# Recurrence chain in both directions at once, the first output projection as whole fp32 products, and low halves on VectorE in two layers

## Chip, cores and metric

One NeuronCore of a Trainium2 chip runs the whole program. The metric is device time in microseconds of one execution, as the median of several runs.

## What is computed

The reference runs two transformer blocks over 256 tokens of 1024 features in fp32. The first block mixes tokens by three mixers side by side (a recurrence in two directions, neighbourhood attention, a gated convolution), projects their 1024 joined columns with `w_out`, and then runs a layer of selected experts. The second block has four layers, each with two feed-forward parts and an attention. Cut to what the change touches:

```python
def wkv_scan(state0, r, kk, v, decay, b, k, reverse):
    def step(S, inp):
        r_t, kk_t, v_t, w_t, b_t, k_t = inp
        sa = jnp.einsum('bhij,bhj->bhi', S, kk_t)
        S = S * w_t[:, :, None, :] - sa[..., None] * b_t[:, :, None, :] + v_t[..., None] * k_t[:, :, None, :]
        return S, jnp.einsum('bhij,bhj->bhi', S, r_t)
    return lax.scan(step, state0, (r, kk, v, decay, b, k), reverse=reverse)

# rwkv_mixer: four heads of 64, 256 context tokens and then 256 own tokens, once forwards and once backwards
    for d, reverse in enumerate((False, True)):
        ctx_state, y_c = wkv_scan(state0, *c_common, *c_dirs[d], reverse=reverse)
        _, y_l = wkv_scan(ctx_state, *l_common, *l_dirs[d], reverse=reverse)
    out_l = rwkv_output(ys_l[0] + ys_l[1], pl[0], pl[1], pl[2], pl[5], g_up, r_k, lnx_g)

# token_mixing, and first_block behind it
    yl = jnp.concatenate([y_rw_l, y_na_l, y_sc_l], axis=-1) @ w_out
    xl = xl + g1 * yl

# stick_breaking_mixer and diff_attention_mixer: the second block's layers 1 and 2
    q, k, v = jnp.split(h @ w_in, 3, axis=-1)
```

## The kernel before

Everything is written by hand as a row of blocks. In a block each engine has its own instruction list, engines wait for each other by semaphores, and a barrier of all engines ends the block. All weights come as one stream of items, 1024 rows by 256 columns (1 MB each), through a ring of six slots (`core.ring`, filled by SyncE in `issue_w`); a slot is loaded again once `w_used` says that its item has been read.

**Two kinds of product.** Where the text says "whole", TensorE multiplies fp32 by fp32 (two records in the trace for each product). Everywhere else a matrix is split: ScalarE rounds an item to a high half (`split_hi`, L199), VectorE or GpSimd subtracts it to make the low half (`split_lo`, L204), the activations are split in the same way, and TensorE makes three passes (`in_three`, L286 to L288).

**The chain, `rw_chain_stage`.** The 512 steps of the recurrence are gathered into eight chunks of 64 tokens (`NCH`). A tile stage ahead of it has made, for each chunk, direction and head, a 64x64 map `psi`, an offset `gamma` and a decay `p_end`. A chain step multiplies the state by `psi` on TensorE (L2551), adds `gamma` (VectorE, L2574) and multiplies by `p_end` (VectorE, L2577). Direction 0 lies in partitions 0 to 63 and direction 1 in 64 to 127 of the same tiles. Each direction has its own semaphores, its own four products, its own two VectorE operations and its own PSUM bank:

```python
for n in range(1, NCH):
    for d in range(2):
        pe.wait_ge(kept[d].sem, kept[d].at(n))
        for h in range(RW_H):
            last = pe.matmul(core.ps[part(d), d, h * DH:(h + 1) * DH], rw.psi[part(d), n, h, :],
                             rw.state[part(d), n, h, :], start=True, stop=True)
        last.then_inc(moved[d].sem, 1)
```

Behind the last step TensorE makes the outputs of the four own chunks (L2559, 32 products) and VectorE adds them to `rw.y` (L2580).

**The output block, `rw_output_stage`.** ScalarE makes the gate's sigmoid, TensorE two gate products (L2625). VectorE normalizes `rw.y` in some fifteen operations, the last of them times the gate (L2656). TensorE transposes the result (L2631) and ScalarE copies it into columns 0 and 1 of `outT` (L2618). Columns 2 to 7 of `outT` come from the other mixers and have been there since before the recurrence.

**The first output projection, `out_projection`** is a block of its own behind that (called in `first_block`, L3508). ScalarE and VectorE split `outT` (L1079, L1089), ScalarE and GpSimd split the four items of `w_out`, and TensorE makes 4 items x 2 token tiles x 8 row blocks x 3 passes = 192 products. The next stage, `mixed_stage`, begins with VectorE at L3008.

**Projections of the second block's layers 1 and 2, `projections`,** called by `stick_stage` and `diff_stage`: twelve items, three passes each, the results copied alternately by ScalarE (even units) and VectorE (odd units). GpSimd makes the low halves of eleven items (three are ready beforehand, and two belong to what follows). Without `beside` GpSimd has that work, with it VectorE.

## Time and profile before

| | us |
|---|---|
| runs (three), median | 3455.42 |
| runs, lowest and highest | 3451.01 and 3456.6 |
| the profiled execution | 3451.66 |
| its span, on which all rows below count | 3449.4 |
| chain: first to last VectorE operation | 416.73 to 436.49 |
| output block, up to ScalarE's copy into `outT` | 437.00 to 448.01 |
| first output projection, up to TensorE's last product | 448.28 to 481.56 |
| projections of layer 1 (stick) | 1994.2 to 2054.83 |
| projections of layer 2 (diff) | 2541.9 to 2602.56 |

A row of a timeline gives the start, the length, the engine, the line of the kernel, the operation, what is written and what is read, how many instructions are merged in it, and in brackets how long the engine stood idle before and what ended that. PE is TensorE, PEld its weight loads, DVE VectorE, ACT ScalarE, POOL GpSimd, SP SyncE. A name with a q is an engine's queue, mostly a barrier.

### The profile page before, as it was taken

What the parts mean: (1) busy time and instruction counts of PE and PEld (TensorE: products, weight loads), DVE (VectorE), ACT (ScalarE), POOL (GpSimd) and SP (SyncE); (2) the same over time, 40 slices, a digit from 0 to 9 for tenths busy, and PEclk for the clock granted to TensorE, in tenths of its full rate; (3) what the DMA queues carried; (4) which work ended last, traced back from release to release, by engine and by line L of the source; (5) the groups of instructions that cost most, each with busy time, mean ns of one, the idle gap of its engine ahead of it and who ended that gap; (6) DMA issues with size and microseconds to landing.
All of it is one profiled execution on the core that took longest, in us unless ns stands there. A gap on an engine that the chain in (4) does not pass through costs nothing. (4 is left out here: it accounts for less than half of the span.)

```text
span 3449.4 us, 48268 instructions
## 1 busy us (share of the span) xinstructions
PE 2970.2 (86%) x18879; PEld 2376.9 (69%) x18879; DVE 2497.8 (72%) x4429; ACT 1334.8 (39%) x2189; POOL 503.8 (15%) x307
## 2 busy tenths in 40 slices
PE   7976865666655599989999998999998999999999
PEld 4856753222211188978888887888887888888887
DVE  3677738889999788676878726888835886567655
ACT  1042111111111154465454545445445545455643
POOL 1010024555555300000000050000041000000000
PEclk9998877787877799999999999999998999999999
DMA  8932328999999976524859631958652774553253
GB/s 350 384 136 110 114 80 358 410 403 410 415 411 409 400 312 264 202 75 191 350 187 371 225 148 50 380 225 338 264 197 80 311 268 183 184 196 123 83 186 122
DMA packets 122952, 853.93 MB, mean 248 GB/s; under 512 B 17412, under 2 KB 18436, under 8 KB 20868
## 3 DMA queue, kind: packets, MB, share of 16 engines
q1 hardware_dynamic: 85604, 582.56, 43.8%
q0 software_dynamic: 36864, 268.45, 19.1%
q8 instruction: 128, 2.10, 0.2%
q14 instruction: 68, 0.56, 0.1%
q10 hardware_dynamic: 288, 0.26, 0.0%
HBM read 850.11 MB, written 1.11 MB: 247 GB/s over the span
## 5 line engine op out<-in xcount | busy, mean ns | idle before, releaser
L204 DVE TENSOR_TENSOR w_lo<-w_ring,w_hi 128x2048 fp32r<-128x2048 f32 x297 | 678.9, 2288 | 296.1 <-ACT w_hi L199 295.9
L700 PE MATMUL ps<-h_pair,w_hi 128*128 128x512 f32 x2560 | 889.8, 397 | 2.6 <-PEq L1047 1.3
L199 ACT ACTIVATE w_hi<-w_ring 128x2048 fp32r<-128x2048 f32 x330 | 630.5, 1913 | 377.7 <-PE ps L288 291.0
L704 PE MATMUL ps<-h_pair,w_lo 128*128 128x256 f32 x2560 | 665.8, 281 | 0.0
L700 PEld LDWEIGHTS ps<-h_pair,w_hi 128*128 128x128 f32 x2560 | 464.3, 188 | 93.0 <-issue 4.0
L704 PEld LDWEIGHTS ps<-h_pair,w_lo 128*128 128x128 f32 x2560 | 483.1, 189 | 29.2
L3211 PE MATMUL ps<-expert_rows,expert_diag 128*128 128x512 f32 x412 | 283.1, 824 | 215.5 <-ACT expert_diag L3255 215.5
L272 DVE CUSTOM_DVE_ANT_0 a_ring<-a_ring,cond_row 128x1024 f32<-128x1024 f32 x288 | 341.0, 1235 | 63.3 <-DMA a_ring<-in_t_stream 61.0
L3211 PEld LDWEIGHTS ps<-expert_rows,expert_diag 128*128 128x128 f32 x412 | 89.7, 240 | 386.3 <-ACT expert_diag L3255 313.8
L204 POOL TENSOR_TENSOR w_lo<-w_ring,w_hi 128x2048 fp32r<-128x2048 f32 x26 | 120.3, 4641 | 1512.4 <-ACT w_hi L199 1512.4
L3164 POOL DMA_INDIRECT expert_rows<-in_experts,expert_idx x206 | 277.6, 1348 | 302.6 <-DVE expert_sum L3367 171.0
L3351 DVE CUSTOM_DVE_ANT_0 expert_rows<-expert_rows,h 128x1024 f32<-128x1024 f32 x206 | 246.8, 1220 | 54.1 <-DMA expert_rows<-in_experts,expert_idx 53.9
L286 PE MATMUL ps<-w_hi,hid_hi 128*128 128x512 f32 x704 | 278.5, 396 | 4.6 <-DVE hid_lo L842 4.6
L288 PE MATMUL ps<-w_hi,hid_lo 128*128 128x512 f32 x704 | 276.6, 393 | 0.0
L287 PE MATMUL ps<-w_lo,hid_hi 128*128 128x512 f32 x704 | 274.3, 390 | 0.0
L286 PE MATMUL ps<-h_pair,w_hi 128*128 128x256 f32 x768 | 219.1, 285 | 7.8 <-DVE h_pair L490 4.2
L287 PE MATMUL ps<-h_pair,w_hi 128*128 128x256 f32 x768 | 217.3, 283 | 0.0
L288 PE MATMUL ps<-h_pair,w_lo 128*128 128x256 f32 x768 | 217.3, 283 | 0.0
L3238 ACT ACTIVATE expert_coef<-expert_dot 128x2 f32<-128x2 f32 x128 | 26.0, 203 | 467.9 <-DVE expert_dot L3351 467.9
L286 PE MATMUL ps<-w_hi,h_pair 128*128 128x256 f32 x544 | 156.7, 288 | 18.5 <-POOL w_lo L204 9.5
L286 PEld LDWEIGHTS ps<-h_pair,w_hi 128*128 128x128 f32 x768 | 147.3, 192 | 13.7 <-DVE h_pair L490 9.1
L287 PE MATMUL ps<-w_lo,h_pair 128*128 128x256 f32 x544 | 155.7, 286 | 0.0
(474 smaller groups left out, 5005.0 us busy)
## 6 DMA issues: line engine op xcount, KB each, us to landing
w_ring<-in_w_stream SPq DMA_DIRECT2D x376, 1024.0 KB, 4.9
a_ring<-in_a_stream SPq DMA_DIRECT2D x108, 1024.0 KB, 8.4
a_ring<-in_t_stream SPq DMA_DIRECT2D x36, 1024.0 KB, 10.0
a_ring<-in_m_stream SPq DMA_DIRECT2D x8, 1024.0 KB, 7.0
alibi<-in_alibi SPq DMA_DIRECT2D x3, 2048.0 KB, 7.7
cond_row<-in_cond_row SPq DMA_DIRECT2D x8, 512.0 KB, 3.9
expert_rows<-in_experts,expert_idx POOLq DMA_INDIRECT x206, 11.8
gates<-mod_rows SPq DMA_DIRECT2D x3, 1024.0 KB, 5.8
```

The costliest lines, as they stand in the source:

```text
L199: act.activation(self.w_halves(n)[0], self.w_item(n), ACT.Copy).then_inc(self.hi_made, 1)
L204: pool.tensor_tensor(self.w_halves(n)[1], self.w_item(n), self.w_halves(n)[0], ALU.subtract).then_inc(self.lo_made, 1)
L272: last = dve.tensor_tensor_reduce(rows, rows, cond_row, 1.0, 0.0, ALU.mult, ALU.add, cols[:, b:b + 1])
L286: pe.matmul(out, stationary[0], moving[0], start=start, stop=False)
L287: pe.matmul(out, stationary[0], moving[1], start=False, stop=False)
L288: return pe.matmul(out, stationary[1], moving[0], start=False, stop=stop)
L700: both = lambda: pe.matmul(core.ps[:, bank, :], w_hi[:, k, cols], core.h_pair[:, :, k, :], start=k == 0, stop=k == KD - 1)
L704: pe.matmul(core.ps[:, bank, 0:T], w_lo[:, k, cols], core.h_split[0][:, k, :], start=False, stop=False)
L3164: pool.indirect_dma_start(rows(slot), None, core.io["experts"], bass.IndirectOffsetOnAxis(ap=idx[:, n // UNIT, at:at + 1], axis=0)).then_i ...
L3211: last = pe.matmul(core.y[:, 2 * t + half, :], diag[:, b % G_BATCHES, n % PER_BATCH, :], rows(n % G_SLOTS)[:, D + half * BANK:D + (half + ...
L3238: act.activation(coef[:, b % G_BATCHES, :], dot[:, b % G_BATCHES, :], ACT.Gelu_apprx_tanh).then_inc(acts.sem, 1)
L3351: last = dve.tensor_tensor_reduce(u, u, core.h2[:, tile_of(n), :], 1.0, 0.0, ALU.mult, ALU.add, dot[:, b % G_BATCHES, e:e + 1])
```

## The change

It does three things.

The chain takes both directions in one step: eight products behind one wait, alternating between the directions, both in PSUM bank 0, and one addition and one multiplication over all 128 partitions. The last step (the state behind the last chunk, which nobody reads) is left out. The own chunks' output products no longer follow the chain but stand in the steps 4 to 7, and steps 1 to 3 have one product of the output projection each.

The first output projection is made of whole fp32 products, 64 of them (`out_product`), in the chain (3) and in the output block (61): 22 behind the gate products, the four transposes, 23 more, and then the 16 that need columns 0 and 1 of `outT`. The separate block, its splitting, and its call are gone. SyncE's loads of the next four items move into the output block, and the two small transposes for `mod_turned` use bank 2 instead of bank 4.

In `stick_stage` and `diff_stage` the call of `projections` gets a `beside` that does nothing, which moves the low halves from GpSimd to VectorE.

```diff
-        projections(core, 12, units, tables=[(n.after[:], "after")], led=LEAD)
+        projections(core, 12, units, tables=[(n.after[:], "after")], led=LEAD, beside=lambda eng, u, copied: None)
...
         projections(core, 12, units, tables=[(core.alibi[:], "alibi")], led=LEAD,
+                    beside=lambda eng, u, copied: None,
...
+OUT_ITEMS = D // WN
+OUT_EARLY = [(n, t, k) for n in range(OUT_ITEMS) for t in range(TT) for k in range(2, KD)]
+OUT_IN_CHAIN = 3
+OUT_BEHIND_GATE = 22
+
+
+def out_product(core, pe, outT, first, n, t, k):
+
+    return pe.matmul(core.y[:, 2 * t + n // 2, (n % 2) * WN:(n % 2 + 1) * WN], outT[:, k, t * P:(t + 1) * P],
+                     core.w_item(first + n)[:, k, :], start=(k == 2 and n % 2 == 0), stop=(k == 1 and n % 2 == 1))
...
+            for n in range(OUT_ITEMS):
+                core.w_wait(pe, first + n)
+            early = iter(OUT_EARLY[:OUT_IN_CHAIN])
             for n in range(1, NCH):
-                for d in range(2):
-                    pe.wait_ge(kept[d].sem, kept[d].at(n))
+                pe.wait_ge(kept.sem, kept.at(n))
+                if n < NCH - 1:
                     for h in range(RW_H):
-                        last = pe.matmul(core.ps[part(d), d, h * DH:(h + 1) * DH], rw.psi[part(d), n, h, :],
-                                         rw.state[part(d), n, h, :], start=True, stop=True)
-                    last.then_inc(moved[d].sem, 1)
-            for d in range(2):
-                for x in range(TT):
-                    for c in range(2):
-                        n = place_of(TT + x, c, d)
-                        for h in range(RW_H):
-                            last = pe.matmul(
-                                core.ps[c * CHUNK:(c + 1) * CHUNK, 2 + d, x * RW_W + h * DH:x * RW_W + (h + 1) * DH],
-                                rw.qT[part(d), x, h, c * CHUNK:(c + 1) * CHUNK], rw.state[part(d), n, h, :],
-                                start=True, stop=True)
-                last.then_inc(y_done.sem, 1)
+                        for d in range(2):
+                            last = pe.matmul(core.ps[part(d), 0, h * DH:(h + 1) * DH], rw.psi[part(d), n, h, :],
+                                             rw.state[part(d), n, h, :], start=True, stop=True)
+                    last.then_inc(moved.sem, 1)
+                if n < NCH // 2:
+                    out_product(core, pe, outT, first, *next(early))
+                    continue
+                if n == NCH // 2:
+                    pe.wait_ge(kept_rows.sem, kept_rows.at(2))
+                for h in range(RW_H):
+                    for d in range(2):
+                        x, c = chunk_at(n, d)
+                        last = pe.matmul(
+                            core.ps[c * CHUNK:(c + 1) * CHUNK, 2 + d, x * RW_W + h * DH:x * RW_W + (h + 1) * DH],
+                            rw.qT[part(d), x, h, c * CHUNK:(c + 1) * CHUNK], rw.state[part(d), n, h, :],
+                            start=True, stop=True)
+            last.then_inc(y_done.sem, 1)
...
-            for n in range(NCH):
-                for d in range(2):
-                    new = rw.state[part(d), n + 1, :, :]
-                    end = wide(rw.p_end[part(d), n, :], DH)
-                    src = rw.gamma[part(d), n, :, :]
-                    if n:
-                        dve.wait_ge(moved[d].sem, moved[d].at(n))
-                        core.dve_steps.done(dve, dve.tensor_tensor(
-                            new, heads(core.ps[part(d), d, 0:RW_W]), src, ALU.add))
-                        src = new
-                    dve.tensor_tensor(new, src, end, ALU.mult).then_inc(kept[d].sem, 1)
+            for n in range(NCH - 1):
+                new, src = rw.state[:, n + 1, :, :], rw.gamma[:, n, :, :]
+                if n:
+                    dve.wait_ge(moved.sem, moved.at(n))
+                    core.dve_steps.done(dve, dve.tensor_tensor(new, heads(core.ps[:, 0, 0:RW_W]), src, ALU.add))
+                    src = new
+                dve.tensor_tensor(new, src, wide(rw.p_end[:, n, :], DH), ALU.mult).then_inc(kept.sem, 1)
+            dve.wait_ge(y_done.sem, y_done.at(1))
...
+        @block.sync
+        def _(sp):
+            core.issue_w(sp, OUT_ITEMS)
...
+            behind = OUT_IN_CHAIN + OUT_BEHIND_GATE
+            for product in OUT_EARLY[OUT_IN_CHAIN:behind]:
+                out_product(core, pe, outT, first, *product)
             pe.wait_ge(done.sem, done.at(1))
             for k in range(2):
                 for x in range(TT):
                     last = pe.transpose(core.ps[:, 1, k * T + x * P:k * T + (x + 1) * P],
                                         rw.y[:, x, k * P:(k + 1) * P], core.ident[:])
             last.then_inc(turned.sem, 1)
+            for product in OUT_EARLY[behind:]:
+                out_product(core, pe, outT, first, *product)
+            pe.wait_ge(kept.sem, kept.at(1))
+            for n in range(OUT_ITEMS):
+                for t in range(TT):
+                    for k in range(2):
+                        last = out_product(core, pe, outT, first, n, t, k)
+                last.then_inc(core.w_used, 1)
...
-        with ExitStack() as s0:
-            core.start_splits(s0)
-            out_projection(core, core.hT, ahead=0)
```

How the change moves instructions shows at three places. First TensorE in the chain's steps. Before, `state_kept0` and `state_kept1` are the directions' own semaphores, and `rw_qT` belongs to the output products:

```order
L2551 MATMUL ps<-state,psi 64x64 [waits state_kept0]
L2551 MATMUL ps<-state,psi 64x64 x3
L2551 MATMUL ps<-state,psi 64x64 [waits state_kept1]
L2551 MATMUL ps<-state,psi 64x64 x3
L2559 MATMUL ps<-state,rw_qT 64x64 x32
```

The same place now, from the third step to the end (`w_ring,hT` is a product of the output projection; `hT` is the name under which `outT` is kept):

```order
L2574 MATMUL ps<-state,psi 64x64 [waits state_kept]
L2574 MATMUL ps<-state,psi 64x64 x7
L2525 MATMUL ps<-w_ring,hT 128x256
L2574 MATMUL ps<-state,psi 64x64 [waits state_kept]
L2574 MATMUL ps<-state,psi 64x64 x7
L2585 MATMUL ps<-state,rw_qT 64x64 [waits mod_chunk_rows]
L2585 MATMUL ps<-state,rw_qT 64x64 x7
```

Two waits a step have become one, and the 32 products from the end stand eight by eight behind the steps.

Second TensorE in the output block and behind it, before:

```order
L2625 MATMUL ps<-g_up,gT 128x256 [waits rw_consts,rw_gate]
L2625 MATMUL ps<-g_up,gT 128x256
L2631 MATMUL ps<-identity,rw_y 128x128 [waits rw_done]
L2631 MATMUL ps<-identity,rw_y 128x128 x3
L2600 UNCONDITIONAL_BRANCH
L1055 UNCONDITIONAL_BRANCH [waits barrier_Pool_Activation_PE_DVE_SP_release]
L286 MATMUL ps<-w_hi,h_pair 128x256 [waits rw_consts,w_lo_made]
```

and now:

```order
L2653 MATMUL ps<-g_up,gT 128x256 [waits rw_consts,rw_gate]
L2653 MATMUL ps<-g_up,gT 128x256
L2525 MATMUL ps<-w_ring,hT 128x256 x22
L2662 MATMUL ps<-identity,rw_y 128x128 [waits rw_done]
L2662 MATMUL ps<-identity,rw_y 128x128 x3
L2525 MATMUL ps<-w_ring,hT 128x256 x23
L2525 MATMUL ps<-w_ring,hT 128x256 [waits rw_out_kept]
```

The products stand around the transposes, with no barrier and no wait for halves in between.

Third VectorE in the projections of layer 1, before:

```order
L976 UNCONDITIONAL_BRANCH [waits barrier_Pool_Activation_PE_DVE_SP_release]
L280 TENSOR_SCALAR qT<-ps 128x512 [waits w_used] x2
L280 TENSOR_SCALAR kT<-ps 128x512 [waits w_used] x2
L280 TENSOR_SCALAR v<-ps 128x2x256 [waits w_used] x2
L917 UNCONDITIONAL_BRANCH
```

and now:

```order
L976 UNCONDITIONAL_BRANCH [waits barrier_Pool_Activation_PE_DVE_SP_release]
L204 TENSOR_TENSOR w_lo<-w_ring,w_hi 128x2048 [waits w_hi_made]
L280 TENSOR_SCALAR qT<-ps 128x512 [waits w_used]
L204 TENSOR_TENSOR w_lo<-w_ring,w_hi 128x2048 [waits w_hi_made] x2
L280 TENSOR_SCALAR qT<-ps 128x512 [waits w_used]
L204 TENSOR_TENSOR w_lo<-w_ring,w_hi 128x2048 [waits w_hi_made] x2
L280 TENSOR_SCALAR kT<-ps 128x512 [waits w_used]
```

One subtraction stands ahead of the first copy, and two ahead of each later one.

## Rows read from the trace of the kernel before

**Rows 1.** The page's busy time, share of the span and instructions, TensorE.

```profile
PE 2970.2 (86%) x18879; PEld 2376.9 (69%) x18879; DVE 2497.8 (72%) x4429; ACT 1334.8 (39%) x2189; POOL 503.8 (15%) x307
```

**Rows 2.** Busy time by stretch: stretch, length, each engine's, PEclk, DMA share, GB/s.

```profile
416.70:431.20 14.50, 13.93 (x112) 12.23 (x113) 11.30 (x27) 0.42 (x2) 0.00 (x0) 0.50 0.39 148
...
436.50:448.00 11.50, 3.19 (x8) 1.89 (x8) 8.72 (x15) 3.78 (x5) 0.00 (x0) 0.50 0.00 0
448.00:456.90 8.90, 0.00 (x0) 0.00 (x0) 2.50 (x4) 7.60 (x8) 4.55 (x2) 0.50 0.00 0
456.90:460.00 3.10, 3.09 (x14) 3.10 (x15) 0.00 (x0) 0.00 (x0) 3.10 (x1) 0.50 0.03 5
460.00:481.60 21.60, 21.55 (x180) 21.35 (x178) 0.00 (x0) 1.92 (x1) 10.66 (x3) 1.00 0.42 146
...
500.40:504.40 4.00, 3.99 (x10) 3.19 (x11) 1.76 (x1) 0.00 (x0) 0.00 (x0) 0.50 0.79 258
```

**Rows 3.** Timeline of VectorE and TensorE in the chain.

```profile
416.00 0.42 DVE L2403 TENSOR_TENSOR rw_y<-rw_y,ps 128x256 f32<-128x256 f32 x1
...
416.73 0.87 DVE L2577 TENSOR_TENSOR state<-gamma,p_end 64x256 f32<-64x256 f32 x2 [0.30 <-PEq L2273]
...
417.24 1.60 PE L2551 MATMUL ps<-state,psi 64*64 64x64 f32 x16
...
418.39 0.42 DVE L2574 TENSOR_TENSOR state<-ps,gamma 64x256 f32<-64x256 f32 x1 [0.80 <-PE ps L2551]
...
419.32 2.44 PE L2551 MATMUL ps<-state,psi 64*64 64x64 f32 x17 [0.47 <-DVE state L2577]
...
435.80 0.69 DVE L2580 TENSOR_TENSOR rw_y<-rw_y,ps 128x512 f32<-128x512 f32 x1 [1.33 <-PE ps L2559]
```

**Rows 4.** Timeline of TensorE in the tile stage, products in pairs.

```profile
400.98 3.11 PE L2432 MATMUL ps<-gates 64*64 64x64 f32 x96 [0.25 <-DVE gates L2373]
```

**Rows 5.** Timeline of TensorE in the output block and the first output projection.

```profile
438.76 2.08 PE L2625 MATMUL ps<-g_up,gT 128*128 128x256 f32 x4 [3.07 <-ACT gT L2614]
446.26 1.11 PE L2631 MATMUL ps<-identity,rw_y 128*128 128x128 f32 x4 [5.42 <-DVE rw_y L2656]
456.91 0.58 PE L286 MATMUL ps<-w_hi,h_pair 128*128 128x256 f32 x1 [9.53 <-POOL w_lo L204]
...
481.28 0.28 PE L288 MATMUL ps<-w_hi,h_pair 128*128 128x256 f32 x1
```

**Rows 6.** Timeline of TensorE in the expert layer's first projections, whole fp32.

```profile
500.41 9.11 PE L3180 MATMUL ps<-hT,w_ring 128*128 128x256 f32 x32 [0.93 <-PEq L2996]
...
511.21 7.07 PE L3180 MATMUL ps<-hT,w_ring 128*128 128x256 f32 x32
```

**Rows 7.** Timeline of SyncE before the chain, and of VectorE behind the projection.

```profile
398.73 7.05 SPq L183 DMA_DIRECT2D w_ring<-in_w_stream  x2
...
482.36 2.87 DVE L3008 TENSOR_TENSOR gated<-ps,rows 128x512 f32<-128x512 f32 x4 [30.92 <-PEq L1047]
```

**Rows 8.** The page's costliest group: the low half on VectorE.

```profile
L204 DVE TENSOR_TENSOR w_lo<-w_ring,w_hi 128x2048 fp32r<-128x2048 f32 x297 | 678.9, 2288 | 296.1 <-ACT w_hi L199 295.9
```

**Rows 9.** Waits in layer 1's projections: total us, times, longest.

```profile
PEld ps L286 <- POOL w_lo L204: 1.3, 1, 1.3
```

**Rows 10.** Timeline of the projections' first and last pieces, layer 1, then 2.

```profile
1996.71 9.22 POOL L204 TENSOR_TENSOR w_lo<-w_ring,w_hi 128x2048 fp32r<-128x2048 f32 x2 [822.48 <-ACT w_hi L199]
...
2050.23 4.60 POOL L204 TENSOR_TENSOR w_lo<-w_ring,w_hi 128x2048 fp32r<-128x2048 f32 x1 [1.52 <-ACT w_hi L199]
2053.52 0.69 DVE L280 TENSOR_SCALAR v<-ps 128x512 f32<-128x512 f32 x1 [10.82 <-PE ps L288]
2055.15 1.28 ACT L1220 ACT_TABLE_LOAD   x1 [4.99 <-PEq L917]
...
2597.96 4.60 POOL L204 TENSOR_TENSOR w_lo<-w_ring,w_hi 128x2048 fp32r<-128x2048 f32 x1 [1.52 <-ACT w_hi L199]
2601.24 0.69 DVE L280 TENSOR_SCALAR v<-ps 128x512 f32<-128x512 f32 x1 [10.83 <-PE ps L288]
```

More of the change, by code:

```diff
@@ L2057, in place_of, with chunk_at @@
     return NCH // 2 * (t // TT) + (NCH // 2 - 1 - n if d else n)
+def chunk_at(n, d):
+    m = n - NCH // 2
+    return divmod(NCH // 2 - 1 - m if d else m, 2)
 RW_CONSTS = 16 * 8
@@ L2507, in rw_tile_stage, with rw_chain_stage @@
             w[n][d].passed(count)
-def rw_chain_stage(core, rw, m):
+OUT_ITEMS = D // WN
[5 more added lines that the diff above has]
+                     core.w_item(first + n)[:, k, :], start=(k == 2 and n % 2 == 0), stop=(k == 1 and n % 2 == 1))
+def rw_chain_stage(core, rw, m, outT):
     nc = core.nc
-    moved = [core.semaphore_of(f"state_moved{d}") for d in range(2)]
-    kept = [core.semaphore_of(f"state_kept{d}") for d in range(2)]
+    first = core.w_taken
+    moved, kept = core.semaphore_of("state_moved"), core.semaphore_of("state_kept")
     y_done = core.semaphore_of("rw_y_done")
@@ L2537, in _ @@
             act.wait_ge(chunks.sem, chunks.at(1))
-            act.activation(m.turned[:, 0, :], core.y[0:in_rest, 0, 0:P], ACT.Copy).then_inc(kept_rows.sem, 1)
-            act.activation(m.turned[0:in_all - in_rest, 1, :], core.y[0:in_all - in_rest, 0, P:2 * P],
+            act.activation(m.turned[:, 0, :], core.ps[0:in_rest, 2, 0:P], ACT.Copy).then_inc(kept_rows.sem, 1)
+            act.activation(m.turned[0:in_all - in_rest, 1, :], core.ps[0:in_all - in_rest, 2, P:2 * P],
                            ACT.Copy).then_inc(kept_rows.sem, 1)
@@ L2543, in _ @@
         def _(pe):
-            pe.transpose(core.y[0:in_rest, 0, 0:P], m.cols[:].rearrange("p v k -> p (v k)"), core.ident[:])
-            pe.transpose(core.y[0:in_all - in_rest, 0, P:2 * P], core.gate_cols[:].rearrange("p v k -> p (v k)"),
-                         core.ident[:]).then_inc(chunks.sem, 1)
+            pe.transpose(core.ps[0:in_rest, 2, 0:P], m.cols[:].rearrange("p v k -> p (v k)"), core.ident[:])
+            pe.transpose(core.ps[0:in_all - in_rest, 2, P:2 * P],
+                         core.gate_cols[:].rearrange("p v k -> p (v k)"), core.ident[:]).then_inc(chunks.sem, 1)
@@ L2578, in _ @@
+            dve.wait_ge(y_done.sem, y_done.at(1))
             for d in range(2):
-                dve.wait_ge(y_done.sem, y_done.at(d + 1))
                 core.dve_steps.done(dve, dve.tensor_tensor(
                     rw.y[:], rw.y[:], core.ps[:, 2 + d, :].rearrange("p (t n) -> p t n", t=TT), ALU.add))
-    for d in range(2):
-        moved[d].passed(NCH - 1)
-        kept[d].passed(NCH)
-    y_done.passed(2)
+    moved.passed(NCH - 2)
+    kept.passed(NCH - 1)
+    y_done.passed(1)
     chunks.passed(1)
@@ L2597, in rw_output_stage @@
     done, turned = core.semaphore_of("rw_done"), core.semaphore_of("rw_turned")
+    kept = core.semaphore_of("rw_out_kept")
+    first = core.w_taken
     consts = core.semaphore_of("rw_consts")
@@ L2617, in _ @@
             act.wait_ge(turned.sem, turned.at(1))
-            act.activation(outT[:, 0:2, :], core.ps[:, 1, :].rearrange("p (k n) -> p k n", k=2), ACT.Copy)
+            act.activation(outT[:, 0:2, :], core.ps[:, 1, :].rearrange("p (k n) -> p k n", k=2),
+                           ACT.Copy).then_inc(kept.sem, 1)
         @block.tensor
@@ L2657, in _ @@
                               ALU.mult).then_inc(done.sem, 1)
-    for x in (gate, gates, var, root, done, turned):
+    for x in (gate, gates, var, root, done, turned, kept):
         x.passed(1)
@@ L2985, in recurrent_mixer @@
             rw_tile_stage(core, rw, a, t, mods, room)
-        rw_chain_stage(core, rw, m)
+        rw_chain_stage(core, rw, m, outT)
         rw_output_stage(core, rw, a, outT)
```

## Prediction

> **What bounds the kernel now.** I read the page first, for the share of each engine [rows 1]: TensorE is busy for 86% of the span, so the kernel as a whole is a TensorE kernel, and time is to be had only where TensorE stands still or does work that need not be done. Then I cut the end of the recurrence into stretches [rows 2]. From 448.0 to 456.9 us TensorE does nothing at all, while ScalarE and GpSimd make the halves of the first output weights; before that, from 436.5 to 448.0, it is busy for 3.19 of 11.5 us. Those are the 20 us in which the output projection could have been running. Third comes the timeline of the chain [rows 3]: there TensorE is called busy for 13.93 of 14.5 us [rows 2], yet its rows only answer VectorE's. The loop of one direction is what sets the pace: products start at 417.24, the addition follows at 418.39, a multiplication, and the next products start at 419.32. That is 2.08 us for a step, 1.15 of it on TensorE. Two directions need four VectorE operations of some 0.45 us in that time, 1.8 us, so VectorE is nearly, but not quite, the bound. Last come the waits of the two attention projections [rows 8 to 10].
>
> The profiled execution took 3451.66 us, 3.76 less than the median of the three runs (3455.42). Sums below are made against the profiled one, and the saving is then taken off the median.
>
> **The change part by part.**
>
> *The chain.* VectorE loses half of its operations: one over 128 partitions takes the place of two over 64. A row of that shape, 128x256 with one input from PSUM, took 0.42 us, as long as one over 64 partitions [rows 3]. TensorE now gets eight small products behind one wait, alternating between directions, which use different halves of rows and columns of the array. Do such pairs run side by side? In the tile stage 96 records of such pairs took 3.11 us, 0.032 us each [rows 4]. One after another they would cost about 0.055 (a 128x256 record at the same clock is spaced 7.07/32 = 0.221, and these are a quarter as wide [rows 6]), 5.3 us in all. So they do, and eight cost what four did: the loop stays 1.15 + two operations + hand-overs = 2.08 us. What is saved is length: six such steps instead of seven, the last state no longer waited on, and the output products, which now follow the last step in a row, spread into the steps. Worked out: products of step 1 start at 417.24 as now, those of step 7 at 417.24 + 6 x 2.08 = 429.72; they take 1.15, then two additions of 0.69 with a gap of 0.04, end 432.29. Now the last addition ends at 435.80 + 0.69 = 436.49 [rows 3]. That is 4.2 us. Between the issue of one step's products (eight times 0.11 at the low clock, 0.86) and the next step's 1.2 us are free on TensorE; a step's own output products (0.86) or one early projection product (0.88, twice the 0.442 below) fit. For three steps with little room I take 0.1 off: **4.1 us**. The lower bound is pairs that take turns: 0.88 more in each of seven products, 6.2 us, which leaves -2.0 us; the upper one is the full clock from the start (the clock here is 0.50 [rows 2]): 0.43 less in each of seven, 7.2 us.
>
> The Trainium skill, TensorEngine Tiling (Array Packing), section Restrictions and Gotchas, speaks against this: it says that different row tiles cannot access the same PSUM bank at once, and the change puts both directions into bank 0 where they had a bank each. By that rule the chain would come out at the lower bound, -2.0 us instead of 4.1. The tile stage's rows do not agree: those pairs, too, write two halves of one bank.
>
> *The output projection.* Removed: the splitting of outT and of four weight items (ScalarE, GpSimd, VectorE), a block of its own with its barrier, and 192 products in three passes. Added: 64 whole fp32 products. These are not cheaper: 16 took 7.07 us at full clock, 0.442 each [rows 6], against three passes spaced 0.12 (180 records in 21.6 us [rows 2]), 0.36. So 5.2 us are lost on TensorE, and the gain is all in the start. The first ready moment is behind the gate products at 438.76 instead of 456.91 [rows 5]. From there TensorE has two gate products and 61 others in a row (three lie in the chain): 63 x 0.442 = 27.85 us. The four transposes come between (1.11 at the low clock [rows 5], 0.5 at the full one). Does the queue stall there? 22 products stand ahead of them and last until some 450 us even at full clock; the transposes' input is ready at 446.26 now [rows 5], so they wait for nothing, and the 23 products behind them (10 us) hide ScalarE's copy. The weights lie in the ring long before, since the last loads were issued by 405.8 [rows 7]. The four loads that follow are now issued in the last 5 us, where they used to be spread; their first reader is the third head's projection, which stands behind the one at 511.21 [rows 6], so nobody waits. What remains is the clock. After a pause such a stream starts at the low one: it rose after 3.1 us at 460.0, and after 4.0 us at 504.4 [rows 2, 6]. Four microseconds at half speed lose 2.0. With 0.3 for the last product to drain: 438.76 + 27.85 + 0.5 + 2.0 + 0.3 = 469.4, against 481.28 + 0.28 = 481.56 [rows 5]: **12.1 us**. Bounds: 2.0 more where the clock is full at once; with it low throughout, 14.3 us slower (below). VectorE's next operation stood 0.8 us behind TensorE's last product [rows 7] and will again. Behind it everything, the expert gathers too, follows that end, so the saving is kept.
>
> *Low halves on VectorE, in two layers' projections.* Eleven subtractions each move from GpSimd (4.6 us) to VectorE (2.29 [rows 8]). Only the first and the last matter. The first item's half is made from 1996.71 to 2001.3 on GpSimd, and TensorE waited 1.3 us for it [rows 9, 10]; on VectorE it ends at 1999.0, 1.0 us ahead of the need. At the end GpSimd finishes at 2050.23 + 4.60 = 2054.83 and the next block follows 0.3 us behind; VectorE's last copy ended at 2053.52 + 0.69 = 2054.21, so 0.62 are free [rows 10]. VectorE's copies now queue behind subtractions that wait for ScalarE, but TensorE reuses a bank only eight units later, and the 25 us of new work are spread over a block of 61. The second layer's rows read the same: 2602.56 against 2601.93 [rows 10]. Twice 1.92: **3.8 us**; the bounds are 0 (VectorE becomes the last one) and 3.8.
>
> **Sum:** 4.1 + 12.1 + 3.8 = 20.0 us. 3451.66 becomes 3431.7, and the median 3455.42 becomes **3435.4**.
>
> **The rivals.**
>
> *A. The pairs take turns in the chain.* One shared bank, or products whose weights wait for each other. For it: the chain now has a bank for each direction. Against: the pairs of the tile stage [rows 4]. 20.0 - 6.1 = 13.9 saved, 3441.5 us.
>
> *B. The clock is full from the chain on.* For it: TensorE gets denser, with pairs and full-width products in the steps, and the tile stage ran at the full one. Against: today's chain kept 0.50 although it was 13.93 of 14.5 us busy [rows 2]. Chain 3.0 more, output 2.0 more: 25.0 saved, 3430.4.
>
> *C. Slower: the clock stays low through the output block.* Then 63 products cost 0.884 each, 55.7 us, with 1.11 and 0.3 the end is at 495.9, 14.3 us later than now; less the chain and the projections that is 6.4 us slower, 3461.8. It decides once some 40 us more are spent at the low clock than the four of the sum. For it: fp32 streams have started low, and the chain never rose in 14.5 us. Against: both streams of full-width products rose within 4.0 us.
>
> *D. VectorE makes the halves but the projections are no shorter*, since its copy and its subtraction meet at the end of each block: the change would not do there what it says. For it: the order puts the last two subtractions ahead of the last copy. Against: its input is ready 3 us before that copy is due. 16.2 saved, 3439.2.
>
> **How the numbers follow.** My forecast has 0.70, A 0.08, B 0.12, C 0.05, D 0.05. Runs of the kernel before lie from 4.4 below to 1.2 above their median, which a median of new runs can share. So the range goes from B less 2.5 to A and 2.0: 3428 to 3443.5; it leaves out C and the tails. This kernel can be told from no change from about 0.2% on, 6.9 us: C alone lies near or beyond that on the slow side, and I split it. Faster 0.95, same 0.02, slower 0.03.
>
> **What would show each step.** Chain: additions and multiplications over 128x256, steps 2.1 us apart, 15.6 us from first multiplication to last addition (A: steps near 3.0; B: near 1.7 and a clock over 0.5). Output: no GpSimd subtraction, TensorE busy from the gate products to the end in one piece of about 31 us with no wait at the transposes, and a clock that rises within some 4 us. Projections: no wait of TensorE on the first half, 59 us a block instead of 61. Wrong above all would be a clock that does not rise, or a stretch behind 482 us that gets longer by what the others gave.

## The result and the profile after

The changed kernel takes 3430.99 us (median of four runs, 3427.99 to 3435.20) where the kernel before, beside it, took 3455.60: a ratio of 0.993, with an interval of 0.9916 to 0.9943. That is 24.6 us faster. A second measurement gave 0.9938 (0.9918 to 0.9959, 3433.45 against 3457.46). The forecast was 3435.4, a saving of 20.0. The profiled execution took 3429.53, with a span of 3427.7: 22.1 less than the one before.

By stage, in the profiled executions:

| stage | before, us | after, us | saved | forecast |
|---|---|---|---|---|
| chain, first multiplication to end of the last addition | 19.76 | 14.21 | 5.55 | 4.1 |
| from there to the mixed stage's first VectorE operation | 45.87 | 32.50 | 13.37 | 12.1 |
| projections of layer 1, first copy to ScalarE's table load that opens the next block | 60.92 | 59.16 | 1.76 | 1.9 |
| projections of layer 2, the same | 60.91 | 58.85 | 2.06 | 1.9 |
| sum | | | 22.7 | 20.0 |

Stages whose code is the same in both (the expert layer, the attentions of the second block) differ by up to some 3.5 us either way between the two traces. The expert layer's first 32 records, for instance, took 9.11 us before [rows 6] and 7.14 now, as the clock rose ahead of them. The spans differ by 21.7, which is 1.0 less than the sum of the four rows. One part of that does not look like chance: the attention and its output projection behind the projections of layer 2, unchanged too, got longer (see the low halves below).

The page's busy times, to be read against [rows 1]:

```profile
PE 2959.3 (86%) x18799; PEld 2368.9 (69%) x18799; DVE 2539.5 (74%) x4430; ACT 1325.2 (39%) x2181; POOL 384.2 (11%) x281
```

GpSimd is 119.6 us less busy and VectorE 41.7 us more (22 low halves at 2.29 add 50, and other work of its own has gone): work has moved between engines that set no end. TensorE's busy time is 11 us less.

The chain and the output block by stretch (stretch, length, busy time of PE, PEld, DVE, ACT and POOL with counts, granted clock, DMA share, GB/s), against [rows 2]:

```profile
415.60:421.60 6.00, 5.95 (x54) 3.95 (x54) 2.12 (x5) 0.42 (x2) 0.00 (x0) 0.50 0.43 173
421.60:429.90 8.30, 4.71 (x118) 3.70 (x114) 4.77 (x10) 0.00 (x0) 0.00 (x0) 1.00 0.32 134
429.90:435.20 5.30, 3.06 (x7) 2.52 (x8) 4.55 (x9) 3.19 (x4) 0.00 (x0) 0.68 0.00 0
435.20:461.60 26.40, 26.36 (x124) 22.81 (x122) 4.18 (x7) 0.60 (x1) 0.00 (x0) 1.00 0.16 56
```

The column to look at is the clock. The chain, at 0.50 over its whole length before, is at 0.50 for six microseconds only, and then at 1.00. It falls again ahead of the gate products, while VectorE normalizes, and rises at 435.2.

The timeline of VectorE and TensorE in the chain, against [rows 3]:

```profile
415.65 0.42 DVE L2599 TENSOR_TENSOR state<-gamma,p_end 128x256 f32<-128x256 f32 x1 [0.30 <-PEq L2280]
...
416.22 1.12 PE L2574 MATMUL ps<-state,psi 64*64 64x64 f32 x16
417.27 1.22 PE L2525 MATMUL ps<-w_ring,hT 128*128 128x256 f32 x2
...
417.37 0.42 DVE L2597 TENSOR_TENSOR state<-ps,gamma 128x256 f32<-128x256 f32 x1 [1.30 <-PE ps L2574]
...
419.58 0.42 DVE L2597 TENSOR_TENSOR state<-ps,gamma 128x256 f32<-128x256 f32 x1 [1.33 <-PE ps L2574]
...
422.72 0.68 PE L2574 MATMUL ps<-state,psi 64*64 64x64 f32 x16 [0.36 <-DVE state L2599]
423.44 0.42 DVE L2597 TENSOR_TENSOR state<-ps,gamma 128x256 f32<-128x256 f32 x1 [0.78 <-PE ps L2574]
425.11 0.42 DVE L2597 TENSOR_TENSOR state<-ps,gamma 128x256 f32<-128x256 f32 x1 [0.78 <-PE ps L2574]
...
428.45 1.41 DVE L2602 TENSOR_TENSOR rw_y<-rw_y,ps 128x512 f32<-128x512 f32 x2 [0.79 <-PE ps L2585]
```

From addition to addition a step takes 2.21 us at the low clock (417.37 to 419.58) and 1.67 at the full one (423.44 to 425.11). The eight products are done in 1.12 and 0.68 us. VectorE's wait for them is what shrinks, from 1.33 to 0.78.

The timeline of the output block, TensorE, ScalarE and VectorE, against [rows 5] and the VectorE row of [rows 7]:

```profile
432.14 2.07 PE L2653 MATMUL ps<-g_up,gT 128*128 128x256 f32 x4 [3.74 <-ACT gT L2641]
434.00 10.28 PE L2525 MATMUL ps<-w_ring,hT 128*128 128x256 f32 x44
444.12 0.60 PE L2662 MATMUL ps<-identity,rw_y 128*128 128x128 f32 x4
444.56 17.00 PE L2525 MATMUL ps<-w_ring,hT 128*128 128x256 f32 x78
...
444.75 0.60 ACT L2645 ACTIVATE hT<-ps 128x512 f32<-128x512 f32 x1 [10.83 <-PE ps L2662]
...
462.36 2.87 DVE L3047 TENSOR_TENSOR gated<-ps,rows 128x512 f32<-128x512 f32 x4 [22.78 <-PEq L2623]
```

TensorE has no idle time between 432.14 and 461.56. The transposes stand in the middle of that piece and wait for nothing, and ScalarE's copy (done at 445.35) is needed some 9 us later, by the last 16 of these products. The first operation behind the projection starts at 462.36, 20.0 us earlier than the 482.36 of [rows 7]; 1.1 us of that is the chain's own start, 415.65 instead of 416.73, with which the change has nothing to do.

The timeline of the projections' end in layer 1, VectorE and ScalarE, against [rows 10]:

```profile
1974.13 0.60 ACT L279 ACTIVATE qT<-ps 128x512 f32<-128x512 f32 x1 [7.91 <-PEq L630]
...
2028.69 2.29 DVE L204 TENSOR_TENSOR w_lo<-w_ring,w_hi 128x2048 fp32r<-128x2048 f32 x1 [3.89 <-ACT w_hi L199]
2032.02 0.69 DVE L280 TENSOR_SCALAR v<-ps 128x512 f32<-128x512 f32 x1 [1.04 <-PE ps L288]
2033.29 1.28 ACT L1220 ACT_TABLE_LOAD   x1 [4.63 <-PEq L917]
```

The last low half ends at 2030.98, and VectorE then stands idle for 1.04 us before its last copy. That copy ends the block (2032.71; the next block's table load follows 0.6 us later), where GpSimd ended it before. The wait for the first half [rows 9] is gone.

### The profile page after: what moved, and what is told of

Its sections match the earlier page's. It is cut to its first block and busy times, and to the rows that moved or that the text cites. A ratio compares the mean times of both kernels' runs of the same rounds, so it can differ in the third digit from the quotient of the medians.

```text
span 3427.7 us, 48060 instructions
## 1 busy us (share of the span) xinstructions
PE 2959.3 (86%) x18799; PEld 2368.9 (69%) x18799; DVE 2539.5 (74%) x4430; ACT 1325.2 (39%) x2181; POOL 384.2 (11%) x281
## 3 DMA queue, kind: packets, MB, share of 16 engines
q8 instruction: 127, 2.08, 0.2%
## 5 line engine op out<-in xcount | busy, mean ns | idle before, releaser
L204 DVE TENSOR_TENSOR w_lo<-w_ring,w_hi 128x2048 fp32r<-128x2048 f32 x319 | 729.3, 2288 | 362.2 <-ACT w_hi L199 362.2
L199 ACT ACTIVATE w_hi<-w_ring 128x2048 fp32r<-128x2048 f32 x326 | 623.0, 1913 | 371.8 <-PE ps L288 280.8
L286 PEld LDWEIGHTS ps<-w_hi,hid_hi 128*128 128x128 f32 x704 | 132.5, 188 | 33.1 <-DVE hid_lo L842 8.1
L288 PEld LDWEIGHTS ps<-w_hi,hid_lo 128*128 128x128 f32 x704 | 132.3, 188 | 30.4
L287 PEld LDWEIGHTS ps<-w_lo,hid_hi 128*128 128x128 f32 x704 | 132.2, 188 | 29.6
## 6 DMA issues: line engine op xcount, KB each, us to landing
expert_rows<-in_experts,expert_idx POOLq DMA_INDIRECT x206, 11.8
```

The source lines that it names most:

```text
L199: act.activation(self.w_halves(n)[0], self.w_item(n), ACT.Copy).then_inc(self.hi_made, 1)
L204: pool.tensor_tensor(self.w_halves(n)[1], self.w_item(n), self.w_halves(n)[0], ALU.subtract).then_inc(self.lo_made, 1)
L286: pe.matmul(out, stationary[0], moving[0], start=start, stop=False)
L287: pe.matmul(out, stationary[0], moving[1], start=False, stop=False)
L288: return pe.matmul(out, stationary[1], moving[0], start=False, stop=stop)
```

## The experiments

The open question was why the clock rose in the chain. The main theory (T) says that TensorE's full-width products among the small ones lift it. Its rival says that the pairs alone do, since they make the chain denser. Beside that, each part was run alone for its own share, and the forecast's cover, pairing and pieces were undone one at a time. Ratios are to the kernel before, measured beside each.

**The chain alone.** Of the change only the chain is kept. The three products in it are taken out, and the old output block and projection are back:

```diff
-                    out_product(core, pe, outT, first, *next(early))
...
+            out_projection(core, core.hT, ahead=0)
```

> Only the chain's part: both directions in one step, output products in the steps, no product of the output projection in the chain; the output block, the projection behind it and GpSimd's low halves are those of the kernel before. Theory T (the full-width products in steps 1 to 3 are what lifts TensorE's clock within the chain): the granted clock stays at 0.50 through the chain, all steps last 2.08 us, first multiplication to last addition 15.6 us instead of 19.8, 4.1 us saved in all. Rival R (the paired products themselves lift it): the first three steps last 2.08, the later ones 1.66, 14.0 us in all, some 5.7 saved. If pairs took turns, steps would be near 3.0 us.

Measured: 3450.89 us, ratio 0.998 (0.9965 to 0.9994). The chain took 15.29 us, 4.47 less than before. Its timeline, VectorE, and its windows:

```profile
417.53 0.42 DVE L2592 TENSOR_TENSOR state<-ps,gamma 128x256 f32<-128x256 f32 x1 [1.26 <-PE ps L2570]
...
419.63 0.42 DVE L2592 TENSOR_TENSOR state<-ps,gamma 128x256 f32<-128x256 f32 x1 [1.22 <-PE ps L2570]
...
428.06 0.42 DVE L2592 TENSOR_TENSOR state<-ps,gamma 128x256 f32<-128x256 f32 x1 [1.22 <-PE ps L2570]
```

```profile
421.00:426.00 5.00, 3.88 (x76) 3.50 (x74) 1.75 (x5) 0.00 (x0) 0.00 (x0) 0.50 0.78 324
426.00:431.00 5.00, 3.06 (x56) 2.54 (x52) 2.89 (x6) 0.00 (x0) 0.00 (x0) 0.72 0.00 0
```

Five steps of 2.11 us from the first addition to the last: without the full-width products the clock stays at 0.50 until 428.8, when the steps are over. Here the pairs alone did not lift it in time. This is the chain that the forecast described, with steps of 2.08. Only the last output products ran at the full clock; VectorE waited 0.78 us for them, 0.44 less than for the products of a step.

**The projection alone.** The old chain, the new output block, 25 products behind the gate:

```diff
-OUT_IN_CHAIN = 3
-OUT_BEHIND_GATE = 22
+OUT_IN_CHAIN = 0
+OUT_BEHIND_GATE = 25
```

> Only the projection's part: 64 whole fp32 products in the output block (25 behind the gate products, then the transposes, 23 more, and 16), none in the chain, which is the one of the kernel before. If the gain is the earlier start: gate products to last product about 30.9 us (three products more than in the changed kernel), TensorE in one piece, the next stage 12 to 13 us earlier as counted from the chain's end. Rival (the low clock is carried over from the chain, and in the changed kernel the chain's products shortened it): the clock stays at 0.50 for longer than the 3.1 us seen there and the saving drops to 10 us or less.

Measured: 3441.54 us, ratio 0.995 (0.9931 to 0.9969); chain end to mixed stage 34.43 us, 11.45 less than before. Its windows:

```profile
436.00:441.00 5.00, 2.74 (x7) 2.21 (x8) 4.27 (x8) 3.19 (x4) 0.00 (x0) 0.50 0.00 0
441.00:446.00 5.00, 5.00 (x21) 4.27 (x20) 4.46 (x8) 0.00 (x0) 0.00 (x0) 0.84 0.01 3
```

The gate products start at 438.26 and the clock is low until 442.6 (0.84 in the second window means 1.6 us at half): 4.4 us, where the changed kernel has 3.1. The stretch is 1.93 us longer than in the changed kernel. The three products that lie in the chain there are 1.3 of that (0.434 each, see below), and 1.3 us more at half the speed are the other 0.6. So the saving fell short of the 12 to 13 that were expected and above the 10 of the rival, whose mechanism, a longer low clock, shows with a part of its price.

**The low halves alone.** The kernel before with the two `beside` arguments:

```diff
-        projections(core, 12, units, tables=[(n.after[:], "after")], led=LEAD)
+        projections(core, 12, units, tables=[(n.after[:], "after")], led=LEAD, beside=lambda eng, u, copied: None)
```

> Only the low halves of layers 1 and 2 on VectorE. Theory: TensorE's wait on the first half (1.3 us) and GpSimd's tail (0.6 us) go in each, so from the end of the feed-forward part to the first operation behind the projections 1.9 us less in each layer, 3.8 in all. Rival (VectorE's copy and last subtraction meet): 1.3 or less in each. The total moves by about 0.1%, so the stretches in the trace decide.

Measured: 3452.43 us, ratio 0.9977 (0.9966 to 0.9989). The two blocks are 2.07 and 2.05 us shorter, 4.1 in all; in the changed kernel they are 3.8. The interval (3.8 to 11.8 us saved) is wider than the term, so the stage times decide.

They also show that the blocks' saving does not all arrive behind the layer. From the first copy to VectorE's first operation on the output projection's result (L425), layer 2 took 129.8 to 130.0 us in the three traces with the halves on GpSimd and 128.5 to 129.5 in the eight with them on VectorE: 0.7 less in the mean, not 2. In layer 1 it was 138.2 to 139.8 against 135.1 to 139.4, a difference of 0.9 in the mean that its spread hides. The place that shows in layer 2 is the output projection: its products ran at 0.50 for 2.9 us before (from 2648.54) and for 5.3 us in the changed kernel (from 2628.14). Why the clock rises later there is not shown.

**No projection products in the chain.** The changed kernel without the three:

```diff
-OUT_IN_CHAIN = 3
-OUT_BEHIND_GATE = 22
+OUT_IN_CHAIN = 0
+OUT_BEHIND_GATE = 25
...
-                    out_product(core, pe, outT, first, *next(early))
```

> The changed kernel with one piece undone: no product of the output projection stands in the chain's steps 1 to 3; they stand behind the gate products instead (25 there). Theory T (those three products lift the clock): the granted clock stays at 0.50 for most of the chain, the steps are 2.11 us as with the chain's part alone, the chain lasts 15.3 us instead of 14.2, and the output block is longer by the three products, 1.3 us. Rival: the clock rose at 421.6 by chance; then it rises again there, with steps of 1.66 behind it and a chain near 13.9 us, as its first steps are then 0.1 shorter.

Measured: 3434.42 us in its one run; the chain 14.88 us, the output stretch 33.97 (1.46 longer, of which the three products are 1.3). Its timeline, VectorE, and its windows:

```profile
424.10 0.42 DVE L2596 TENSOR_TENSOR state<-ps,gamma 128x256 f32<-128x256 f32 x1 [1.22 <-PE ps L2574]
...
426.20 0.42 DVE L2596 TENSOR_TENSOR state<-ps,gamma 128x256 f32<-128x256 f32 x1 [1.22 <-PE ps L2574]
...
427.86 0.42 DVE L2596 TENSOR_TENSOR state<-ps,gamma 128x256 f32<-128x256 f32 x1 [0.78 <-PE ps L2574]
```

```profile
421.00:426.00 5.00, 3.88 (x72) 3.51 (x74) 1.70 (x4) 0.00 (x0) 0.00 (x0) 0.50 0.76 318
426.00:431.00 5.00, 2.47 (x65) 2.01 (x58) 3.07 (x6) 0.00 (x0) 0.00 (x0) 0.93 0.00 0
```

Four steps of 2.10 us and one of 1.66: the clock rises at 426.7, 10.7 us after the chain's start, where it rose after 5.9 in the changed kernel and after 7.1 in its second measurement. The theory's direction holds, but its 15.3 was missed: a rise late in the chain came without full-width products too, with the steps that hold output products (32 records instead of 16) ahead of it. In the chain alone, with the same products, the clock rose only 12.9 us after the start.

The rival of chance can be held against all traces with these pairs. The clock is full ahead of the chain in each of them and falls near its start:

| kernel | three products | clock falls, us from the chain's start | rises | chain, us |
|---|---|---|---|---|
| changed kernel | yes | -0.9 | 5.9 | 14.21 |
| no cover at the transposes | yes | -0.9 | 6.0 | 14.22 |
| one more product in steps 4 to 6 | yes | -0.9 | 5.9 | 14.28 |
| changed kernel once more | yes | 0.2 | 7.1 | 14.29 |
| a fuller TensorE | yes | 0.5 | 3.9 | 13.68 |
| the chain alone | no | -0.7 | 12.9 | 15.29 |
| no products in the chain | no | 0.4 | 10.7 | 14.88 |

Up to the rise the five chains with the three products have the same instructions. The rise is up to 3 us apart from one execution to the next, but with the three products it came earlier in all five than in the two without, whether the clock fell ahead of the chain or in it. That speaks against chance, though only two traces stand on the side without.

**One direction after the other.** The same products as in the changed kernel, in another order:

```diff
-                    for h in range(RW_H):
-                        for d in range(2):
+                    for d in range(2):
+                        for h in range(RW_H):
```

> The changed kernel, but a step's eight chain products stand direction by direction (four, then four) instead of in pairs. Theory (pairs run side by side because neighbours use different parts of the array): the second four start late and a step is longer by up to 0.86 us at the low clock and 0.43 at the full one; if TensorE pulls them forward by some, by about half of that; the chain lasts 16 to 19 us instead of 14.2. Rival (the array overlaps them whatever the order): 14.2 us.

Measured: 3436.76 us in its one run; the chain 18.88 us. Its timeline, TensorE and VectorE, and its windows:

```profile
418.11 0.42 DVE L2597 TENSOR_TENSOR state<-ps,gamma 128x256 f32<-128x256 f32 x1 [1.75 <-PE ps L2574]
...
419.16 1.60 PE L2574 MATMUL ps<-state,psi 64*64 64x64 f32 x16
...
420.79 0.42 DVE L2597 TENSOR_TENSOR state<-ps,gamma 128x256 f32<-128x256 f32 x1 [1.80 <-PE ps L2574]
```

```profile
416.00:421.00 5.00, 5.00 (x37) 3.67 (x38) 1.41 (x4) 0.42 (x2) 0.00 (x0) 0.50 0.32 89
421.00:426.00 5.00, 5.00 (x42) 3.58 (x43) 1.49 (x4) 0.00 (x0) 0.00 (x0) 0.50 0.82 341
426.00:431.00 5.00, 4.40 (x67) 4.02 (x65) 1.70 (x4) 0.00 (x0) 0.00 (x0) 0.50 0.00 0
```

The 16 records take 1.60 us instead of 1.12, and a step 2.68 instead of 2.21, both at the low clock. So it is the alternating order that lets the pairs run side by side. The shared bank costs nothing that shows: the kernel before, with a bank for each direction and the same order as here, took the same 1.60 us [rows 3]. And the clock never rises in this chain, although the full-width products are there and TensorE is busy for ten microseconds without a gap. So in this one trace full-width products alone don't do it either: the early rise was seen only with the three products and the alternating pairs together.

**No cover at the transposes.** The 22 products stand behind the transposes:

```diff
-OUT_BEHIND_GATE = 22
+OUT_BEHIND_GATE = 0
```

> The changed kernel with the 22 products that stand behind the gate products moved behind the transposes. Theory (the gain of the projection is the start, not the kind of product): TensorE then stands idle from the gate products until VectorE's result (some 438.9 + 0.7 us) and makes 61 products in a row from there, 26.5 us + 1.6 to 2.2 for the low clock: the next stage comes 6 to 8 us later than in the changed kernel, still 4 to 6 us ahead of the kernel before. Rival (what counts is that no halves are made and no block stands between): no later than in the changed kernel by more than 2 us.

Measured: 3437.06 us in its one run; chain end to mixed stage 40.44 us, 7.9 more than in the changed kernel. Its timeline, TensorE:

```profile
432.50 2.07 PE L2653 MATMUL ps<-g_up,gT 128*128 128x256 f32 x4 [3.74 <-ACT gT L2641]
440.00 1.11 PE L2662 MATMUL ps<-identity,rw_y 128*128 128x128 f32 x4 [5.42 <-DVE rw_y L2695]
440.91 28.95 PE L2525 MATMUL ps<-w_ring,hT 128*128 128x256 f32 x122
```

The wait of 5.42 us for VectorE is back, and the clock rises only at 445.9. This piece of the forecast (22 products cover VectorE's normalization) is worth 7.9 us; what is left of the stretch's saving is 5.4.

**The changed kernel once more.**

> The changed kernel once more, as a measure for the next one and for what its stretches do from run to run: chain 14.2 us, gate products to last product 29.4 us, if the clock rises in the chain as it did; were that chance, the chain is anything between 14.2 and 15.6.

Measured: 3433.45 us (above). The chain took 14.29 us and the stretch behind it 32.67; the clock rose 7.1 us after the chain's start and the steps were 2.21, 2.20, 1.74, 1.67 and 1.67. These two stages repeat within 0.2 us, though the fill below shows a chain of 13.68 with the same steps. The median lies 2.5 us higher, and single runs lie between 3423.65 and 3441.51.

**A fuller TensorE.** If the clock falls because TensorE idles behind the chain, early products put there should keep it up, and shorten the rest. Four stand at the chain's end, eight ahead of the gate's wait, ten behind the gate:

```diff
-OUT_BEHIND_GATE = 22
+OUT_AT_END = 4
+OUT_AHEAD = 8
+OUT_BEHIND_GATE = 10
...
             last.then_inc(y_done.sem, 1)
+            for product in OUT_EARLY[OUT_IN_CHAIN:OUT_IN_CHAIN + OUT_AT_END]:
+                out_product(core, pe, outT, first, *product)
...
+            ahead = OUT_IN_CHAIN + OUT_AT_END
+            for product in OUT_EARLY[ahead:ahead + OUT_AHEAD]:
+                out_product(core, pe, outT, first, *product)
             pe.wait_ge(gate.sem, gate.at(1))
```

> The changed kernel with twelve of the 22 products put where TensorE still stands idle: four at the chain's end, under VectorE's two last additions, and eight ahead of the gate products, under the barrier and ScalarE's table load (TensorE idles from 428.4 to 432.1 there now). Theory (the end of the output block is set by when TensorE starts, and a shorter pause also keeps the clock up): the next stage starts 3 us earlier, 4.7 if the clock no longer falls at 431.8. Rival (the four products hold up the barrier, or the gate comes too late for VectorE): no gain or a loss of some 2 us.

Measured: 3425.96 us (3425.30 to 3427.03), ratio 0.9914 (0.9898 to 0.9931); chain end to mixed stage 28.30 us, 4.2 less than in the changed kernel. Its timeline, TensorE and VectorE, and its windows:

```profile
428.93 1.99 PE L2527 MATMUL ps<-w_ring,hT 128*128 128x256 f32 x8
431.23 3.69 PE L2527 MATMUL ps<-w_ring,hT 128*128 128x256 f32 x16 [0.30 <-PEq L2544]
434.75 1.03 PE L2660 MATMUL ps<-g_up,gT 128*128 128x256 f32 x4
435.62 4.48 PE L2527 MATMUL ps<-w_ring,hT 128*128 128x256 f32 x20
440.45 0.66 PE L2670 MATMUL ps<-identity,rw_y 128*128 128x128 f32 x4 [0.36 <-DVE rw_y L2703]
...
458.75 2.87 DVE L3055 TENSOR_TENSOR gated<-ps,rows 128x512 f32<-128x512 f32 x4 [18.35 <-PEq L2627]
```

```profile
431.00:436.00 5.00, 4.78 (x22) 4.26 (x23) 4.54 (x9) 3.20 (x4) 0.00 (x0) 1.00 0.01 3
436.00:441.00 5.00, 4.64 (x24) 3.80 (x24) 4.19 (x7) 0.00 (x0) 0.00 (x0) 1.00 0.00 0
```

The clock stays at 1.00, and the gate products take 1.03 us instead of 2.07. The gain is 0.5 us under the 4.7 expected for this case; 0.36 of that is the transposes' wait for VectorE, which is back. The 12 products ran in time in which TensorE used to wait. They hold up the gate products by 2.0 us, yet the block ends earlier. Between this median and that of the changed kernel measured beside it (3433.45) lie 7.5 us, though the intervals of this kernel and of the changed one overlap; the 4.2 us of the stage are what the traces show.

**One more product in each of steps 4 to 6.** The same, and `OUT_IN_CHAIN` is 6:

```diff
+                if n < NCH - 1:
+                    out_product(core, pe, outT, first, *next(early))
             last.then_inc(y_done.sem, 1)
```

> The version with products at the chain's end and ahead of the gate products, with one more product in each of the steps 4 to 6, behind their output products. Theory (a step has 0.4 to 0.7 us to spare at the full clock, a product with its weights takes 0.45 to 0.6): three products less at the end, 1.3 us, against 0.1 to 0.2 us in each of three steps: 0.7 to 1.0 us earlier than the version without them. Rival: the steps grow by as much as a product, no gain.

Measured: 3431.15 us, ratio 0.9916 (0.9889 to 0.9943); chain end to mixed stage 27.00 us, 1.3 less than with the fill alone. The chain took 14.28 us against 13.68 there, as the clock rose 2 us later, so both stretches together are 0.7 us shorter (41.29 against 41.98). Its timeline, VectorE:

```profile
423.68 0.42 DVE L2603 TENSOR_TENSOR state<-ps,gamma 128x256 f32<-128x256 f32 x1 [0.78 <-PE ps L2576]
...
425.38 0.42 DVE L2603 TENSOR_TENSOR state<-ps,gamma 128x256 f32<-128x256 f32 x1 [0.82 <-PE ps L2576]
```

The steps take 1.67, 1.71 and 1.67 us: at the full clock a full-width product fits into a step for 0.04 us or nothing. None of this shows in the total, whose runs lie between 3420.49 and 3435.41.

## Why the prediction came out as it did

**What held.** The bound was read from the right place: the 20 us ahead of the projection in which TensorE was busy for 3.19. TensorE is now busy in one piece of 29.4 us from the gate products on (forecast: about 31) with no wait at the transposes, and taking the cover away cost 7.9 us. No reader of the four loads that moved waits for them: the third head's projection starts at 498.00, right behind the second head's scores (from 497.01), with no idle time between. Pairs of one bank run side by side: 16 records in 1.12 us at the low clock and 0.68 at the full one. That also excludes rival A. The Trainium skill, TensorEngine Tiling (Array Packing), section Restrictions and Gotchas, says that different row tiles cannot access the same PSUM bank at once; this trace does not agree, and the chain came out 5.55 us shorter, not 2.0 longer. The projections gave 3.82 for 3.8, for the reason named: VectorE's copy, not a subtraction, now ends the block, so D is out too. That the sum takes the 3.8 on to the end of the kernel was not reasoned, and does not hold in full: behind layer 2 some 0.7 of 2 us were left, and behind layer 1 the traces' spread hides the term.

**Mis-sized: the chain, 4.1 for 5.55.** The step that failed is "the clock here is 0.50", carried over from the chain before to the new one, with "the loop stays 1.15 + two operations + hand-overs = 2.08 us". The chain alone did just that (steps of 2.11, 4.47 us saved, of which 0.4 came from the rise behind its last step). With the three projection products the clock rose after 5.9 us, and the last three steps took 1.67. The prediction gave those products only a cost: 0.1 us for three steps, measured as 0.10 for each of the two that ran at the low clock (2.21 less 2.11). Their gain, the clock, was named only in rival B.

**Mis-sized: the output block, 12.1 for 13.37.** The 1.27 us have four measured terms. "Four microseconds at half speed lose 2.0" was 3.1 us (432.14 to 435.24), 0.45 less lost. The 0.442 for a whole product divides a piece with the end of its last record in it. Here 78 records took 17.00 us; without the last one's 0.28 that is 0.217 from one start to the next, 0.434 for a product, and 63 times 0.008 is 0.5. The 0.3 for the last product to drain was counted twice for the same reason: of its 0.28 us, 0.22 are in the product's own 0.434, so 0.06 were due, 0.24 less. The transposes took 0.44 instead of 0.5. In the projection alone, behind the old chain, the low stretch was 4.4 us, near the forecast; the 3.1 us followed a chain that ended at the full clock.

**Rivals.** What came lies between the forecast and B: its mechanism, the full clock in the chain, came for the second half of the chain. Of B's 5.0 extra us the clock gave 1.9 (1.45 in the chain, 0.45 in the block). That the measured saving of 24.6 lies so near B's 25.0 is luck: the stages give 22.7, and 0.8 of what the block gave beyond its forecast are sizes put too high, not the clock. C, the clock that stays low, did not come: in every run with whole products in the output block the clock was full at the latest 5.9 us after the gate products or (without the cover) the transposes had begun.

**The parts and the whole.** Alone the parts save 4.47, 11.45 and 4.1 in their stages, together 20.0 us. That this is the forecast's own sum is chance, as its terms are off by 0.4, 0.7 and 0.3 either way. The changed kernel saves 22.7. The difference of 2.7 arises between the first two parts: the three products are done in the chain's waits instead of in the output block (1.3), the clock rises earlier in the chain (1.1), and the low stretch behind it is shorter (0.6); the projections gave 0.3 less. The rest of the measured 24.6 lies within the runs' spread of several microseconds. Stages of unchanged code make it: the one around the first `nsa_stage` took between 187.5 and 196.2 us in the traces of all these kernels.

**Still open.** What decides when the clock rises in the chain. With the same products in the chain it rose 10.7 and 12.9 us after the start in two kernels without the three, and 3.9 to 7.1 in five traces with them. That it is earlier with the three is what these seven traces show; the reason they do not show: with the directions one after the other it did not rise at all, though TensorE was recorded as busy as in the changed kernel. Open too is why the clock takes back a part of the low halves' gain behind the projections.

## What to carry to other kernels

Before carrying a clock over from the old trace, ask what the change puts onto TensorE in that stretch: work of a later stage that fits into its waits can gain by the clock besides the time that it saves later (here 0.7 us of the chain besides 1.3 us of the output block, each against the kernel without the three products). Measure a saving at the end of the stage that follows, not only where it arises: of the 2 us of layer 2's projections 0.7 were left behind its attention. Where an engine waits for a normalization, put independent products on both sides of the wait, ahead of the waiting instruction too, as long as they delay it by less than they save (here 2.0 against 4.2 us net). Two directions of a recurrence in two halves of the array need an alternating order of issue: without it 0.9 us were left of the chain's 5.55.

## What the runs showed of the hardware

- Products on two 64x64 tiles of the array that write two halves of one PSUM bank overlap more if issued in turn: 16 records took 1.12 us alternating and 1.60 direction by direction, both at the low clock.
- A TensorE that is recorded as busy is not enough for the full clock: with the directions one after the other it was busy for 10.0 of 10.0 us, full-width products included, and stayed at 0.50 (one trace); the chain before was busy for 13.93 of 14.5 us at 0.50 [rows 2].
- One full-width product in a step of the chain costs 0.10 us at the low clock, and at most 0.04 at the full one.
